# Three of a decoder step's modulation units move from the prompt attention's loop into the state-space tiles

## The chip, the core and the metric

One core of a Trainium2 chip runs one program: TensorE (PE, matrix products, with its weight loads shown as PEld), VectorE (DVE), ScalarE (ACT), GpSimd (POOL) and SyncE (SP), which issues most of the transfers. Each engine works through its own list in order and waits on semaphores for the others. Sixteen DMA engines carry data from the chip's memory. The metric is the device time of one execution, in microseconds.

## The reference

One step of a small decoder for two groups of tokens: one prompt of 256 tokens, and eight running sequences of 8 tokens each with 1024 cached tokens. Every layer is scaled and shifted by six vectors that come from a condition `c` (one row for the prompt and eight for the sequences):

```python
mod = jax.nn.silu(c) @ p['w_mod'][i] + p['b_mod'][i]      # w_mod: (2 layers, 1024, 6 * 1024)
sh1, sc1, g1, sh2, sc2, g2 = jnp.split(mod[:, None, :], 6, axis=-1)
hn = _rmsnorm(x, p['norm1_g'][i]) * (1.0 + sc1) + sh1
...
# layer 0: differential attention and an RWKV-7 state recurrence, side by side
S_t = S_{t-1} (diag(w_t) - kk_t (kk_t*a_t)^T) + v_t k_t^T ;  y_t = S_t r_t
out = jnp.concatenate([oa, ob], axis=-1) @ p['w_out_e'][j]
# then SwiGLU; layer 1: chunked spatial gating, then two of eight experts; a last norm
```

The modulation is small arithmetic on large weights: nine rows times 1024 x 6144, for two layers. Layer 0 needs its first two vectors (sh1, sc1) at once. The other ten are first needed behind the mixers, so their products can stand in many places.

## The kernel before

Sequences run in stages that the engines enter one after the other. The core does the input projection, then **prompt attention**, **sample attention**, the **state-space mixer**, the output projection, and the rest (SwiGLU, layer 1, experts).

**A modulation unit** makes one of the twelve vectors for all nine rows. Its weights are four chunks of 1 MiB, that is 4 MiB. Four engines do it in turn:

- `mod_tensor` (line 332 on) waits until the unit before it is finished (`mod_ready`), then for each of the four chunks until it has landed, and does eight products on it (line 340). After the last product it waits for ScalarE and turns the result with two transposes (line 346).
- `mod_scalar` (line 350 on) waits for all four chunks' products and copies the row out of PSUM (line 352).
- `mod_vector` (line 356 on) waits for the transposes and adds the bias in eight small steps (line 362), after which `mod_ready` is counted up.

Two units (0 and 1 of `G_MOD0`) open the program, back to back. The other ten (0 to 9 of `G_MOD1`) are placed by hand: 0 ahead of the prompt attention's loop, 1 to 3 one in each turn of that loop, 4 behind it, 5 in the preparation of the state-space mixer (`rwkv_prep_*`), 6 to 9 behind the four state-space tiles.

**The ring.** Weights go through `ring`, four slots of one chunk each, so exactly one unit fits. SyncE's `load_weights` (from line 2467) issues a chunk's load (line 2477) when the chunk that had the slot has been read (`chunk_done`). The key pages of the sample attention are issued by the same list: `first_keys` (first sequence) stands in it ahead of the last four chunks of the first `N_MOD_ATTN`, `other_keys` behind them, and `other_keys` also waits for the end of the prompt attention.

**Prompt attention** handles a pair of heads a turn, in two query blocks. VectorE finds the maxima from the scores (lines 794 to 801). Then ScalarE takes the exponentials (833). VectorE makes the masked queries of the next pair (786) and normalises the weights (811 to 820). TensorE turns them (769), does the next pair's scores (758) and multiplies by the values (779). The unit stands at the end of the turn on all three engines: on TensorE behind the value products, on ScalarE behind the next pair's exponentials, and on VectorE behind the next pair's maxima and ahead of the queries of the pair that follows.

**State-space mixer.** Four tiles, two for the prompt (128 tokens each) and two for the sequences (32 tokens each). `rtile_scalar` opens each with three exponentials (line 1376). VectorE then scales the tile's operands (1269) and TensorE turns them (1415). A tile is a long chain of small products and element steps, ending with VectorE's write of `yT` (1365). TensorE starts the tile's unit when `yT` is written. Because each engine's list is in order, ScalarE's copy for the unit stands ahead of the next tile's exponentials. Behind the last tile come the closing steps `rwkv_post_*` (1565 to 1612) and the output projection (458).

Of the kernel before, what the change touches and what calls it, by code (L numbers as in the profile page):

```python
# [52 lines left out]
SH1, SC1, G1, SH2, SC2, G2 = (KT * i for i in range(6))  # L53

N_MOD_A, N_MOD_B = 2 * 4, 10 * 4
N_MOD_ATTN = 5 * 4
N_IN_E, N_OUT_E, N_GU, N_DN = 13, 4, FT, 8
N_IN_O, N_OUT_O, N_EXP = 16, 8, 12
G_MOD0 = 0
# [1 line left out]
G_MOD1 = G_IN_E + N_IN_E  # L61
# [104 lines left out]
def program(nc, ctx, a, o):  # L166
# [3 lines left out]
    def sem(name):  # L170
        return ctx.enter_context(nc.semaphore(name))
# [145 lines left out]
    def three_passes(out, w, x, first, last):  # L317
# [8 lines left out]
    silu_ready, modrow_ready, mod_turned, mod_ready = (  # L326
        sem("silu_ready"), sem("modrow_ready"), sem("mod_turned"), sem("mod_ready"))
# [21 lines left out]
    def mod_scalar(act, g0, u, unit):  # L349
        act.wait_ge(chunk_done, RING * u + (g0 + RING + DONE0))  # L350
        act.wait_ge(mod_ready, unit + 1)
        nc.scalar.activation(modrow[:, :], ps[:, 5, 0:2 * P], ACT.Copy).then_inc(chunk_read, 4)
        act.drain().then_inc(modrow_ready, 1)
# [786 lines left out]
    def rwkv_prep_scalar(act):  # L1140
        act.drain()
        nc.scalar.activation(sub_sq[:, :, :], mixT[:, 0:4, :], ACT.Square).then_inc(sub["sq"], 1)
        act.wait_ge(rp["lora"], 1)
        act.wait_ge(kv_stored, 32)
        for j in range(4):
            nc.scalar.activation(cumprev[:, j, :], ps[:, j, 0:T], ACT.Sigmoid, bias=w0c[:, j:j + 1])
        for j in range(4):
            last = nc.scalar.activation(aval[:, j, :], ps[:, 4 + j, 0:T], ACT.Sigmoid,
                                        bias=a0c[:, j:j + 1])
        last.then_inc(rp["sig"], 1)  # L1150
        act.wait_ge(rp["kk_sum"], 1)
        nc.scalar.activation(kk_rows, ps[:, 0, 0:T], ACT.Sqrt).then_inc(rp["kk_root"], 1)
        act.wait_ge(sub["var"], 1)
        nc.scalar.activation(sub_rows, sub_rows, ACT.Sqrt).then_inc(sub["root"], 1)
        mod_scalar(act, G_MOD1, 5, 7)

    def rwkv_prep_tensor(pe):
        pe.wait_ge(rp["gates"], 1)
        pe.wait_ge(rwkv_in, 64)
        pe.wait_ge(mod_ready, 7 + 1)  # L1160
        for par in range(2):
            pe.wait_ge(sa_act[par].sem, sa_act[par].at("ms", NB // 2 - 1))
        for j in range(4):
            nc.tensor.matmul(ps[:, j, 0:T], waup[0:64, j * P:j * P + P], xb[0:64, 12, :],
                             start=True, stop=True)
        for j in range(4):
            mm = nc.tensor.matmul(ps[:, 4 + j, 0:T], waup[64:P, j * P:j * P + P], xb[64:P, 12, :],
                                  start=True, stop=True)
        mm.then_inc(rp["lora"], 1)
        pe.wait_ge(rp["kk_sq"], 1)  # L1170
        pe.wait_ge(rp["sig"], 1)
        head_sums(tmpR, 0).then_inc(rp["kk_sum"], 1)
        pe.wait_ge(sub["sq"], 1)
        head_sums(sub_sq, 4).then_inc(sub["sum"], 1)
        mod_tensor(pe, G_MOD1, 5, 7)
        pe.wait_ge(rp["kk_scale"], 1)
        head_cast(kk_rows, 0).then_inc(rp["kk_cast"], 1)
        pe.wait_ge(sub["scale"], 1)
        pe.wait_ge(rp["kk_read"], 1)
        head_cast(sub_rows, 0).then_inc(sub["cast"], 1)  # L1180

    def rwkv_prep_vector(dve):
        dve.wait_ge(rwkv_in, 64)
        dve.wait_ge(sa_pe[1].sem, sa_pe[1].at("F", NB // 2 - 1))
        for j in range(4):
            nc.vector.tensor_scalar(kk[:, j, :], xk[:, j, :], kkc[:, j:j + 1], None, ALU.mult)
        dve.drain()
        nc.vector.tensor_tensor(tmpR[:, :, :], kk[:, :, :], kk[:, :, :], ALU.mult
                                ).then_inc(rp["kk_sq"], 1)
        nc.vector.memset(S9[:, 0, :], 0.0)  # L1190
        nc.vector.memset(Sbd[:, :, :], 0.0)
        nc.vector.memset(ATm[:, :, :], 0.0)
        dve.wait_ge(rp["sig"], 1)
        flat = "p j t -> p (j t)"
        for j in range(4):
            nc.vector.tensor_scalar(kmod[:, j, :], aval[:, j, :], 1.0, kac[:, j:j + 1],
                                    ALU.subtract, ALU.mult)
        dve.wait_ge(rp["kk_root"], 1)
        nc.vector.tensor_scalar(kk_rows, kk_rows, 1e-12, None, ALU.max)
        dve.drain()  # L1200
        nc.vector.reciprocal(kk_rows, kk_rows).then_inc(rp["kk_scale"], 1)
        dve.wait_ge(sub["sum"], 1)
        nc.vector.tensor_scalar(sub_rows, ps[:, 4, 0:T], 1.0 / DV, RMS_EPS, ALU.mult,
                                ALU.add).then_inc(sub["var"], 1)
        nc.vector.tensor_tensor_scan(cum[:, :, :].rearrange(flat), scan_keep,
                                     cumprev[:, :, :].rearrange(flat), 0.0, ALU.mult, ALU.add)
        dve.drain()
        nc.vector.tensor_tensor(cumprev[:, :, :], cum[:, :, :], cumprev[:, :, :], ALU.subtract)
        nc.vector.scalar_tensor_tensor(kmod[:, :, :].rearrange(flat), kmod[:, :, :].rearrange(flat),
                                       1.0, xk[:, :, :].rearrange(flat), ALU.add, ALU.mult)  # L1210
        dve.wait_ge(sub["root"], 1)
        nc.vector.reciprocal(sub_rows, sub_rows).then_inc(sub["scale"], 1)
        dve.wait_ge(rp["kk_cast"], 1)
        nc.vector.tensor_tensor(kk[:, :, :], kk[:, :, :], ps[:, 0:4, 0:T], ALU.mult
                                ).then_inc(rp["kk_read"], 1)
        dve.drain()
        nc.vector.scalar_tensor_tensor(nb[:, :, :].rearrange(flat), kk[:, :, :].rearrange(flat),
                                       -1.0, aval[:, :, :].rearrange(flat), ALU.mult, ALU.mult)
        dve.wait_ge(sub["cast"], 1)
        nc.vector.tensor_tensor(mixT[:, 0:4, :], mixT[:, 0:4, :], ps[:, 0:4, 0:T], ALU.mult  # L1220
                                ).then_inc(sub["done"], 1)
        dve.drain().then_inc(rp["prep"], 1)
        nc.vector.tensor_scalar(mixT[:, 0:4, :], mixT[:, 0:4, :], sgc, 1.0 - LAM_INIT, ALU.mult,
                                ALU.mult)
        mod_vector(dve, 7)


    PER = ["turn"] + [f"{x}{h}" for x in ("s1", "s2", "s3", "s4", "s5", "s6", "s7", "s8")
# [354 lines left out]
    def rwkv_post_vector(dve):  # L1583
# [27 lines left out]
        dve.drain()  # L1611
        nc.vector.tensor_tensor(yT, yT, gg[:, :, :], ALU.mult).then_inc(mix_ready, 1)

    def rwkv_scalar(act):
        rwkv_prep_scalar(act)
        for part in range(2):
            with act.Fori(0, 2) as i:
                rtile_scalar(act, part, i)
                mod_scalar(act, G_MOD1, i + (6 + 2 * part), i + (8 + 2 * part))
        rwkv_post_scalar(act)  # L1620

    def rwkv_vector(dve):
        rwkv_prep_vector(dve)
        dve.drain().then_inc(r_dve, RD0)
        with dve.Fori(0, 2) as i:
            rtile_vector(dve, 0, i)
            mod_vector(dve, i + 8)
        nc.vector.memset(st[:, :, :], 0.0)
        dve.drain()
        with dve.Fori(0, 2) as i:  # L1630
            rtile_vector(dve, 1, i)
            mod_vector(dve, i + 10)
        rwkv_post_vector(dve)

    def rwkv_tensor(pe):
        rwkv_prep_tensor(pe)
        for part in range(2):
            with pe.Fori(0, 2) as i:
                rtile_tensor(pe, part, i)
                pe.wait_ge(r_dve, rdve[part].at("yt", i))  # L1640
                mod_tensor(pe, G_MOD1, i + (6 + 2 * part), i + (8 + 2 * part))
        rwkv_post_tensor(pe)


# [920 lines left out]
    def _(act):  # L2565
# [14 lines left out]
        mod_scalar(act, G_MOD1, 0, 2)  # L2580
        with act.Fori(0, 3) as j:
            pattn_scalar(act, j, True)
            mod_scalar(act, G_MOD1, j + 1, j + 3)
        pattn_scalar(act, 3, False)
        mod_scalar(act, G_MOD1, 4, 6)
        sattn_newvalues(act, 0, 0)
        sattn_exp(act, 0, 0)
        sattn_scalar(act, 0, True, True)
# [40 lines left out]
    def _(dve):  # L2629
# [22 lines left out]
        mod_vector(dve, 2)  # L2652
        with dve.Fori(0, 3) as j:
            pattn_vector(dve, j, True)
            mod_vector(dve, j + 3)
        pattn_vector(dve, 3, False)
        for par in range(2):
            sattn_queries(dve, par, 0)
        mod_vector(dve, 6)
        sattn_max(dve, 0, 0)  # L2660
        sattn_weights(dve, 0, 0)
        with dve.Fori(0, NB // 2 - 1) as i:
# [19 lines left out]
    def _(pe):  # L2682
# [14 lines left out]
        mod_tensor(pe, G_MOD1, 0, 2)  # L2697
        with pe.Fori(0, 3) as j:
            pattn_tensor(pe, j, True)
            mod_tensor(pe, G_MOD1, j + 1, j + 3)  # L2700
        pattn_tensor(pe, 3, False)
        mod_tensor(pe, G_MOD1, 4, 6)
        sattn_scores(pe, 0, 0)
        pe.wait_ge(mod_ready, 7 + 1)
        sattn_tensor(pe, 0, True, True)
        with pe.Fori(1, NB // 2 - 1) as i:
            sattn_tensor(pe, i, False, True)
# [100 lines left out]
```

## Time and profile before

| | |
|---|---|
| median of 3 runs (lowest to highest) | 1756.62 us (1755.41 to 1758.41) |
| the profiled execution: its own time | 1756.74 us |
| the profiled execution: its span, first to last instruction | 1754.4 us |
| prompt attention's loop and its last pair, from the trace | about 173 to 248 us |
| sample attention | about 248 to 356 us |
| state-space mixer | about 356 to 719 us |
| mean granted clock of TensorE | 0.884 of full speed |
| mean transfer rate | 183 GB/s |

The span is what lies between the first and the last instruction; 2.3 us of the execution's time lie around it. A row of the timeline gives the start and the duration of a merged group of instructions. In brackets it says how long the engine was idle before the group and what ended that. TensorE works in fp32 here, so that one product appears as two records.

### The profile page before, as it was taken

Reading aid. Unit: us, or ns where it says so; the run is one execution under the profiler, and the core shown is the slowest. Engines: PE = TensorE matmul, PEld = TensorE weight load, DVE = VectorE, ACT = ScalarE, POOL = GpSimd, SP = SyncE. Lnnn points to the kernel's source line nnn. Section 1 sums busy time; section 2 is a strip of 40 time slices with the busy share of each in tenths; the row PEclk is TensorE's granted clock in tenths of the full one; section 3 lists DMA queues with packets and bytes.
Section 4 is the critical chain, followed back from the end, with each engine's and each line's share of the span. In section 5 each row is a group of like instructions: output and inputs, shape, how many; then the busy total and the mean of one; then the engine's idle time right before and its main releaser. Section 6 shows DMA issues by size and latency. Waiting matters only on the chain.

```text
span 1754.4 us, 28598 instructions
## 1 busy us (share of the span) xinstructions
PE 1504.4 (86%) x11093; PEld 1352.1 (77%) x11093; DVE 1034.0 (59%) x1341; ACT 649.9 (37%) x733; POOL 168.6 (10%) x119
## 2 busy tenths in 40 slices
PE   3796559859696977789999989999699999999993
PEld 2795335428595866479999979899499999999993
DVE  3555554263434535455544655757588888788785
ACT  2102222222120211134433222533466776677761
POOL 1101003300000000010005420315100000000000
PEclk9898779867685767889999989999699999999996
DMA  8344689920202021224444343335278888888881
GB/s 345 105 158 165 222 306 329 379 96 1 97 0 96 1 96 62 108 76 157 151 162 165 116 179 121 120 112 182 99 279 324 298 304 305 318 301 300 315 299 64
DMA packets 48526, 320.88 MB, mean 183 GB/s; under 512 B 6016, under 2 KB 6160, under 8 KB 19344
## 3 DMA queue, kind: packets, MB, share of 16 engines
q1 hardware_dynamic: 41328, 292.53, 45.8%
q0 software_dynamic: 7136, 27.47, 4.4%
q8 instruction: 44, 0.72, 0.2%
q14 instruction: 18, 0.15, 0.0%
HBM read 315.59 MB, written 4.39 MB: 182 GB/s over the span
## 4 chain that ended last, share of the span: by engine, by line
PE 69%; DVE 11%; issue 9%; ACT 4%; DVEq 2%; DMA 2%; POOL 1%; ACTq 0%; SPq 0%; POOLq 0%
PE ps L320 31%; PE ps L1425 8%; PE ps L2244 4%; PE ps L2246 4%; PE ps L2245 4%; PE ps L340 2%; PE ps L2195 2%; PE ps L458 2%; ACT wexp L309 1%; PE ps L758 1%; PE ps L1415 1%; PE ps L949 1%; DVE hT L2377 1%; PE ps L386 1%; PE ps L2218 1%
## 5 line engine op out<-in xcount | busy, mean ns | idle before, releaser
L2164 DVE TENSOR_TENSOR wexp<-ring,wexp 128x2816 fp32r<-128x2816 f32 x98 | 302.9, 3091 | 65.5 <-ACT wexp L309 65.3
L320 PE MATMUL ps<-hx_hi,wsplit 128*128 128x320 f32 x1120 | 252.0, 314 | 22.8 <-DVE hx_lo L437 18.3
L309 ACT ACTIVATE wexp<-ring 128x2816 fp32r<-128x2816 f32 x98 | 250.8, 2560 | 27.3 <-PE ps L2246 27.2
L320 PEld LDWEIGHTS ps<-hx_hi,wsplit 128*128 128x128 f32 x1120 | 191.4, 192 | 23.6 <-issue 23.6
L320 PE MATMUL ps<-hx_lo,wsplit 128*128 128x320 f32 x560 | 175.5, 313 | 0.0
L2244 PE MATMUL ps<-wexp,xg_hi 128*128 128x352 f32 x512 | 168.4, 329 | 2.7 <-DVE xg_lo L2382 2.7
L2246 PE MATMUL ps<-wexp,xg_lo 128*128 128x352 f32 x512 | 165.3, 323 | 0.0
L2245 PE MATMUL ps<-wexp,xg_hi 128*128 128x352 f32 x512 | 165.0, 322 | 0.0
L1425 PE MATMUL ps<-arena 128*128 128x128 f32 (+1 forms) x960 | 142.4, 324 | 9.6 <-ACT arena L1382 8.9
L1425 PEld LDWEIGHTS ps<-arena 128*128 128x128 f32 (+1 forms) x960 | 138.0, 235 | 14.8 <-ACT arena L1382 10.5
L299 DVE TENSOR_TENSOR wsplit<-ring,wsplit 128x2048 fp32r<-128x2048 f32 (+1 forms) x49 | 115.2, 2352 | 30.7 <-ACT wsplit L309 30.1
L299 POOL TENSOR_TENSOR wsplit<-ring,wsplit 128x2048 fp32r<-128x2048 f32 (+1 forms) x18 | 94.4, 5246 | 373.7 <-ACT wsplit L309 373.7
L320 PE MATMUL ps<-wexp,he_hi 128*128 128x256 f32 x704 | 128.6, 285 | 0.0
L309 ACT ACTIVATE wsplit<-ring 128x2048 fp32r<-128x2048 f32 (+1 forms) x49 | 98.9, 2018 | 75.9 <-PE ps L320 67.2
L320 PEld LDWEIGHTS ps<-wexp,he_hi 128*128 128x128 f32 x704 | 109.6, 192 | 0.0
L320 PEld LDWEIGHTS ps<-hx_lo,wsplit 128*128 128x128 f32 x560 | 107.6, 192 | 0.0
L320 PE MATMUL ps<-wexp,he_lo 128*128 128x256 f32 x352 | 99.6, 283 | 0.0
L2244 PEld LDWEIGHTS ps<-wexp,xg_hi 128*128 128x128 f32 x512 | 96.7, 189 | 3.2 <-issue 3.1
L2245 PEld LDWEIGHTS ps<-wexp,xg_hi 128*128 128x128 f32 x512 | 97.2, 190 | 0.0
L2246 PEld LDWEIGHTS ps<-wexp,xg_lo 128*128 128x128 f32 x512 | 96.7, 189 | 0.0
L320 PE MATMUL ps<-hid_hi,wsplit 128*128 128x320 f32 x352 | 77.6, 309 | 0.0
L1275 DVE TENSOR_TENSOR arena<-ps,consts 128x512 f32<-128x512 f32 x48 | 30.2, 685 | 79.0 <-PE ps L1425 79.0
(387 smaller groups left out, 2710.5 us busy)
## 6 DMA issues: line engine op xcount, KB each, us to landing
ring<-in_exp_w SPq DMA_DIRECT2D x100, 1408.0 KB, 7.5
ring<-in_w_mod SPq DMA_DIRECT2D x48, 1024.0 KB, 7.9
ring<-in_ffn_gu SPq DMA_DIRECT2D x22, 1024.0 KB, 4.8
arena<-in_cache_v POOLq DMA_DIRECT2D x64, 256.0 KB, 5.7
arena<-in_cache_k SPq DMA_DIRECT2D x64, 256.0 KB, 5.9
ring<-in_w_in_o SPq DMA_DIRECT2D x16, 1024.0 KB, 4.9
ring<-in_w_in_e SPq DMA_DIRECT2D x13, 1024.0 KB, 4.8
ring<-in_ffn_down SPq DMA_DIRECT2D x8, 1408.0 KB, 5.9
```

The source lines that it names most:

```text
L299: eng.tensor_tensor(lo, slot_view(g0, k, kt, n), hi.bitcast(F32), ALU.subtract).then_inc(lo_ready, 1)
L309: return nc.scalar.activation(out, in_, ACT.Copy)
L320: mm = nc.tensor.matmul(out, u, v, start=first and p == 0, stop=last and p == 2)
L340: mm = nc.tensor.matmul(ps[32 * c:32 * c + 32, 5, 0:2 * P], cT[:, 2 * k + q, :], w[:, q, 256 * c:256 * c + 256], start=k + q == 0, stop=k ...
L458: mm = nc.tensor.matmul(ps[:, pbank(G_OUT_E, c) + t, 0:T], w[:, q, t * P:t * P + P], mixT[:, q, :], start=q == 0, stop=q == KT - 1)
L1275: nc.vector.tensor_tensor(heads4(dst), heads4(ps[:, b, :]), cst[mask].unsqueeze(1).to_broadcast([P, 4, P]), ALU.mult)
L1425: last = mm_(ps[:, b, k * n:k * n + n], lhsT, rhs, start=True, stop=True)
L2164: eng.tensor_tensor(lo, ring[:, expert_slot(j), :], hi.bitcast(F32), ALU.subtract).then_inc(lo_exp, 1)
L2195: mm = nc.tensor.matmul(ps[:, 6 + a, :], Psel[0:rows, n, :], h2[0:rows, n, cols], start=n == 0 and h2 is h2_hi, stop=n == 2 and h2 is h2_lo)
L2244: nc.tensor.matmul(out, xg_hi[:, q, :], hi[:, q, :], start=q == 0, stop=False)
L2245: nc.tensor.matmul(out, xg_hi[:, q, :], lo[:, q, :], start=False, stop=False)
L2246: mm = nc.tensor.matmul(out, xg_lo[:, q, :], hi[:, q, :], start=False, stop=q == KT - 1)
```

## The change

Units 1, 2 and 3 leave the loop of the prompt attention on TensorE, ScalarE and VectorE. All ten units keep their order, so each one behind that moves up. What was unit 4 behind the loop is now unit 1, and what was unit 5 in the preparation is now unit 2. The tiles do 3 and 4 behind the first, 5 and 6 behind the second, 7 behind the third, 8 behind the fourth, and 9 follows directly behind the loop of the last two tiles. Before, one unit stood behind each tile. So two units stand in a row behind tiles one, two and four, and one behind tile three. SyncE's list has `first_keys` after four chunks instead of after sixteen.

```diff
-N_MOD_ATTN = 5 * 4
+N_MOD_ATTN = 2 * 4
...
     def rwkv_prep_scalar(act):
...
-        mod_scalar(act, G_MOD1, 5, 7)
+        mod_scalar(act, G_MOD1, 2, 4)
...
+    MOD_TILES = (3, 7)
+
     def rwkv_scalar(act):
         rwkv_prep_scalar(act)
         for part in range(2):
             with act.Fori(0, 2) as i:
                 rtile_scalar(act, part, i)
-                mod_scalar(act, G_MOD1, i + (6 + 2 * part), i + (8 + 2 * part))
+                for y in range(2 - part):
+                    mod_scalar(act, G_MOD1, i * (2 - part) + (y + MOD_TILES[part]),
+                               i * (2 - part) + (y + MOD_TILES[part] + 2))
+        mod_scalar(act, G_MOD1, 9, 11)
         rwkv_post_scalar(act)
...
         with dve.Fori(0, 2) as i:
             rtile_vector(dve, 0, i)
-            mod_vector(dve, i + 8)
+            for y in range(2):
+                mod_vector(dve, i * 2 + (y + 5))
...
             rtile_vector(dve, 1, i)
-            mod_vector(dve, i + 10)
+            mod_vector(dve, i + 9)
+        mod_vector(dve, 11)
         rwkv_post_vector(dve)
...
                 pe.wait_ge(r_dve, rdve[part].at("yt", i))
-                mod_tensor(pe, G_MOD1, i + (6 + 2 * part), i + (8 + 2 * part))
+                for y in range(2 - part):
+                    mod_tensor(pe, G_MOD1, i * (2 - part) + (y + MOD_TILES[part]),
+                               i * (2 - part) + (y + MOD_TILES[part] + 2))
+        mod_tensor(pe, G_MOD1, 9, 11)
         rwkv_post_tensor(pe)
...
         with dve.Fori(0, 3) as j:
             pattn_vector(dve, j, True)
-            mod_vector(dve, j + 3)
         pattn_vector(dve, 3, False)
...
         with pe.Fori(0, 3) as j:
             pattn_tensor(pe, j, True)
-            mod_tensor(pe, G_MOD1, j + 1, j + 3)
         pattn_tensor(pe, 3, False)
-        mod_tensor(pe, G_MOD1, 4, 6)
+        mod_tensor(pe, G_MOD1, 1, 3)
```

ScalarE's list in the prompt attention is edited like the other two, and the preparation's three functions and one wait in the sample attention only get the new numbers.

TensorE at the end of the prompt attention's loop, before: the value products (L779), then the unit (L340, L346), then the branch that closes the loop (L2698).

```order
L779 MATMUL ps<-arena 64x128 x4
L332 REGISTER_ALU
L266 ISA
L336 ISA
L340 MATMUL ps<-ring,cT 32x256 x24
L266 ISA
L340 MATMUL ps<-ring,cT 32x256 x8
L346 MATMUL ps<-consts,modrow 128x128 x2
L2698 REGISTER_ALU
L2698 COMPARE_AND_BRANCH
L769 MATMUL ps<-consts,arena 128x128 x8
```

The same place after the change:

```order
L779 MATMUL ps<-arena 64x128 x4
L2706 REGISTER_ALU
L2706 COMPARE_AND_BRANCH
L769 MATMUL ps<-consts,arena 128x128 x8
```

The 32 products and two transposes are gone from the loop; what stands behind them is unchanged.

ScalarE at the end of the loop of the two prompt tiles, before: one copy for the unit (L352), then the branch, behind which the next tile's exponentials (L1376) stand.

```order
L350 ISA
L351 REGISTER_ALU
L352 ACTIVATE modrow<-ps 128x256
L1617 REGISTER_ALU
L1617 COMPARE_AND_BRANCH
```

After the change:

```order
L350 ISA
L351 REGISTER_ALU
L352 ACTIVATE modrow<-ps 128x256
L350 ISA
L351 REGISTER_ALU
L352 ACTIVATE modrow<-ps 128x256
L1619 REGISTER_ALU
L1619 COMPARE_AND_BRANCH
L1619 UNCONDITIONAL_BRANCH
L1619 ISA
L1376 ISA
```

A second copy stands between a tile and the next tile's exponentials.

TensorE behind the last tile, after the change (before, the rows of L340 and L346 behind the branch were not there): the unit inside the loop, the branch, the last unit, then the closing steps (L1565).

```order
L346 MATMUL ps<-consts,modrow 128x128 x2
L1645 REGISTER_ALU
L1645 COMPARE_AND_BRANCH
L340 MATMUL ps<-ring,cT 32x256 x32
L346 MATMUL ps<-consts,modrow 128x128 x2
L1565 MATMUL ps<-hT,consts 128x320 x4
```

The last unit now lies between the last tile and the closing steps.

## Rows read from the trace of the kernel before

**Rows 1.** The page: busy time by engine, and the chain that ended last.

```profile
PE 1504.4 (86%) x11093; PEld 1352.1 (77%) x11093; DVE 1034.0 (59%) x1341; ACT 649.9 (37%) x733; POOL 168.6 (10%) x119
PE 69%; DVE 11%; issue 9%; ACT 4%; DVEq 2%; DMA 2%; POOL 1%; ACTq 0%; SPq 0%; POOLq 0%
```

**Rows 2.** Timeline of VectorE, 190 to 242: start, duration, line, work, [idle before <-ended by].

```profile
193.75 0.17 DVE L801 TENSOR_SCALAR small<-small 128x4 f32<-128x4 f32 x1
...
199.38 1.14 DVE L786 TENSOR_SCALAR arena<-arena,consts 128x256 f32 x4 [0.45 <-issue]
...
215.02 0.17 DVE L801 TENSOR_SCALAR small<-small 128x4 f32<-128x4 f32 x1
218.38 1.53 DVE L362 TENSOR_SCALAR modT<-ps,bmod 128x9 f32 x8 [3.18 <-PE ps L346]
220.32 1.14 DVE L786 TENSOR_SCALAR arena<-arena,consts 128x256 f32 x4 [0.42 <-issue]
...
235.84 0.17 DVE L801 TENSOR_SCALAR small<-small 128x4 f32<-128x4 f32 x1
...
240.69 0.18 DVE L811 RECIPROCAL small<-small 128x4 f32<-128x4 f32 x1
```

**Rows 3.** Timeline of ScalarE around 238, the third turn's unit.

```profile
238.03 0.36 ACT L352 ACTIVATE modrow<-ps 128x256 f32<-128x256 f32 x1
```

**Rows 4.** Timeline of TensorE in the prompt attention.

```profile
160.26 5.97 PE L758 MATMUL ps<-arena 128*128 128x256 f32 x16 [9.86 <-DVE arena L786]
...
205.58 5.44 PE L758 MATMUL ps<-arena 128*128 x16
...
211.81 3.66 PE L340 MATMUL ps<-ring,cT 128*32 128x256 f32 x64
```

**Rows 5.** Timeline of all engines behind tile one, and TensorE behind tile two.

```profile
461.66 5.41 PE L340 MATMUL ps<-ring,cT 128*32 128x256 f32 x64 [2.27 <-DVE hT L1365]
...
467.28 0.39 ACT L352 ACTIVATE modrow<-ps 128x256 f32<-128x256 f32 x1 [25.21 <-PE ps L340]
...
468.48 1.41 DVE L362 TENSOR_SCALAR modT<-ps,bmod 128x9 f32 x8 [7.15 <-PE ps L346]
...
543.99 5.21 PE L340 MATMUL ps<-ring,cT 128*32 128x256 f32 x64 [2.27 <-DVE hT L1365]
```

**Rows 6.** SyncE's weight loads behind tile one, then tile two: durations ns, first and last start.

```profile
L2477 SPq DMA_DIRECT2D ring<-in_w_mod x4: 333/333/333, 463.8 to 467.3; - x4
...
L2477 SPq DMA_DIRECT2D ring<-in_w_mod x4: 332/332/333, 546.1 to 549.4; - x4
```

**Rows 7.** The last of those loads, tile one then two: KB, us from issue to landing.

```profile
ring<-in_w_mod SPq DMA_DIRECT2D x1, 1024.0 KB, 9.0
...
ring<-in_w_mod SPq DMA_DIRECT2D x1, 1024.0 KB, 9.5
```

**Rows 8.** Busy time by microsecond behind tile one; last columns: TensorE's granted clock, DMA share, GB/s.

```profile
470.00:471.00 1.00, 0.00 (x0) 0.00 (x0) 0.00 (x0) 1.00 (x3) 0.00 (x0) 1.00 1.11 467
...
475.00:476.00 1.00, 1.00 (x7) 1.00 (x6) 0.00 (x0) 0.00 (x0) 0.00 (x0) 0.50 0.18 74
```

**Rows 9.** Timeline of TensorE at the program's start, where two units stand back to back.

```profile
20.59 3.66 PE L340 MATMUL ps<-ring,cT 128*32 128x256 f32 x64
...
28.86 4.21 PE L340 MATMUL ps<-ring,cT 128*32 128x256 f32 x48 [3.49 <-DVE modT L362]
34.29 1.07 PE L340 MATMUL ps<-ring,cT 128*32 128x256 f32 x16 [1.22 <-DMA ring<-in_w_mod]
```

**Rows 10.** Timeline: last value products of the prompt attention, and the page loads behind them.

```profile
245.99 1.88 PE L779 MATMUL ps<-arena 128*64 128x128 f32 x12
...
248.63 70.16 SPq L868 DMA_DIRECT2D arena<-in_cache_k  x56
```

**Rows 11.** Timeline: the output projection's weight loads, and the projection.

```profile
692.48 3.75 SPq L2477 DMA_DIRECT2D ring<-in_w_out_e  x4
...
719.40 5.83 PE L458 MATMUL ps<-hT,ring 128*128 128x320 f32 x11 [6.40 <-DVE hT L1612]
```

More of the change, by code:

```diff
@@ L1159, in rwkv_prep_tensor @@
         pe.wait_ge(rwkv_in, 64)
-        pe.wait_ge(mod_ready, 7 + 1)
+        pe.wait_ge(mod_ready, 4 + 1)
         for par in range(2):
@@ L1174, in rwkv_prep_tensor @@
         head_sums(sub_sq, 4).then_inc(sub["sum"], 1)
-        mod_tensor(pe, G_MOD1, 5, 7)
+        mod_tensor(pe, G_MOD1, 2, 4)
         pe.wait_ge(rp["kk_scale"], 1)
@@ L1224, in rwkv_prep_vector @@
                                 ALU.mult)
-        mod_vector(dve, 7)
+        mod_vector(dve, 4)
     PER = ["turn"] + [f"{x}{h}" for x in ("s1", "s2", "s3", "s4", "s5", "s6", "s7", "s8")
@@ L2582, in _ @@
             pattn_scalar(act, j, True)
-            mod_scalar(act, G_MOD1, j + 1, j + 3)
         pattn_scalar(act, 3, False)
-        mod_scalar(act, G_MOD1, 4, 6)
+        mod_scalar(act, G_MOD1, 1, 3)
         sattn_newvalues(act, 0, 0)
@@ L2658, in _ @@
             sattn_queries(dve, par, 0)
-        mod_vector(dve, 6)
+        mod_vector(dve, 3)
         sattn_max(dve, 0, 0)
@@ L2699, in _ @@
             pattn_tensor(pe, j, True)
-            mod_tensor(pe, G_MOD1, j + 1, j + 3)
         pattn_tensor(pe, 3, False)
-        mod_tensor(pe, G_MOD1, 4, 6)
+        mod_tensor(pe, G_MOD1, 1, 3)
         sattn_scores(pe, 0, 0)
-        pe.wait_ge(mod_ready, 7 + 1)
+        pe.wait_ge(mod_ready, 4 + 1)
         sattn_tensor(pe, 0, True, True)
```

## The prediction

> **What bounds the kernel now.** The page comes first: TensorE is busy for 86% of the span and holds 69% of the chain that ended last [rows 1]. That share is a mean over stages, and the two stages that this change touches are chains through three engines rather than stages of a full TensorE. So I read the timelines of VectorE and TensorE in the prompt attention, then all engines behind the first state-space tile, and last SyncE's loads and the transfer rate there. In each of them the reader should look for one thing: which wait ends last.
>
> In the prompt attention a unit's products take 3.66 us on TensorE at full clock, and most of that lies beside VectorE's maxima. It does not all hide. VectorE finishes the maxima at 215.19 (215.02 + 0.17), then stands idle for 3.18 us until the unit's transposes are done, adds the bias for 1.53 us, and only at 220.32 makes the queries with which the next pair starts [rows 2]. The unit holds up the turn.
>
> Behind a tile nothing lies beside the unit. TensorE starts it when the tile's result is written, ScalarE and VectorE were idle for 25.21 and 7.15 us before their parts [rows 5], and the next tile's exponentials stand behind ScalarE's copy. Meanwhile the ring is refilled: the first of four loads leaves at 463.8, the last at 467.3, and that one takes 9.0 us [rows 6, 7]. Nobody needs those chunks for a whole tile, so this costs nothing before.
>
> **Removed: three units in the loop.** From the end of the maxima to the next work of the turn it takes 199.38 - 193.92 = 5.46, 220.32 - 215.19 = 5.13 and 240.69 - 236.01 = 4.68 us [rows 2]. Some of it stays: the branch gap before the queries, 0.45 and 0.42 us [rows 2], and something like 0.3 us (an estimate from those two) where the loop is left. That leaves 5.0 + 4.7 + 4.4 = 14.1 us. What is late next? The reciprocals need ScalarE's exponentials. In the third turn those are over by 238.03, when the unit's copy starts [rows 3]. The second block's reciprocal would be wanted about 2 us behind the first block's, at 236.3 + 2.05 = 238.4 (236.3 is the end of the maxima plus 0.3; the step of 2.05 us is an estimate from the length of that chain in the trace), so ScalarE is just in time. In the first two turns the queries add 1.1 us of slack. TensorE's scores are the other candidate. They take 5.44 us in a turn and took 5.97 us after an idle time of 9.86 us [rows 4]. Without a unit TensorE has a longer idle time in each turn, so the scores may go back toward the longer value; VectorE starts on their first half, so I take 0.1 us a turn, 0.3 in all. **Gain: 13.8 us**, between 12 (all of the 0.53 us in each turn is lost) and 15.3 (5.46 + 5.13 + 4.68, no gap stays).
>
> Is the gain passed on? The pages of the sample attention leave at 248.63, right after the value products end at 247.87 (245.99 + 1.88) [rows 10], so they are bound to the end of the prompt attention and move with it. The unit that stays behind the loop now has its chunks long before. The first sequence's pages now stand behind four chunks on SyncE's list instead of sixteen, and for the four chunks behind the pages a whole loop without a unit is left. Cost of that reordering: nothing, under cover of the loop's 60 us.
>
> **Added: a second unit behind tiles one, two and four.** Call the two units A and B. The ring holds one unit, so B's chunks can only be loaded as A's are read. That is just what the loads behind a tile show today for the chunks of the next tile: the fourth lands at 467.3 + 9.0 = 476.3 behind tile one and at 549.4 + 9.5 = 558.9 behind tile two [rows 6, 7]. Transfers run at 467 GB/s in the middle of this and stop within the microsecond from 475 [rows 8], so it is transfer time and no wait. B's last eight products follow, 1.07 us as in the start of the program [rows 9]: B ends at 477.4 and 560.0. A ends at 461.66 + 5.41 = 467.1 and 543.99 + 5.21 = 549.2 [rows 5]. What follows A today (copy, transposes, bias, exponentials) then follows B, so the pair costs 10.3 and 10.8 us more than the single unit. B's other condition, that A's bias has been added, is met at 468.48 + 1.41 = 469.9 [rows 5] and is long over. The program's start confirms the picture: the second of two adjacent units waits for a transfer and its products end 34.29 + 1.07 - 20.59 = 14.8 us after the first one's began [rows 9]; for tile one that would give 476.4 and, with its slower first chunk, about 477.
>
> Behind tile four the loads of today are the output projection's, from 692.48 [rows 11], at the same spacing; I take the mean, 10.5 us. Those four loads move behind B. They are needed at 719.40 + 10.5 and leave by about 706, so they have twice the 9.0 us they take. Behind tile three nothing changes. **Cost: 10.3 + 10.8 + 10.5 = 31.6 us.** Bounds for one pair: 9.0 us if B's products need no more time behind the last landing, 12.1 us if the loads that B's own first chunks release share the engines with its last chunk for 1.6 us more (the time for which the fourth chunk's remainder is still under way when such a load could start, about 473.5 to 475.2).
>
> The Trainium skill, "DMA: Bandwidth & Descriptors", section "Where 436 GB/s comes from", says that the memory side, about 358 GB/s, limits loads into SBUF. By that page 4 MiB would take 11.7 us instead of some 10 us, which would add about 1.7 us to each pair and bring the forecast to about 1780 us. The trace disagrees (467 GB/s in a microsecond of these loads), and the sum goes by the trace.
>
> **Sum.** 31.6 - 13.8 = +17.8 us on the profiled execution's own 1756.74 us (span 1754.4 and 2.3 us around it) gives 1774.5; the median of the runs, 1756.62, lies 0.1 below it, so I forecast **1774.4 us**, or 1.0% slower.
>
> **Rivals.**
> 1. *The next loads share with B's last chunk.* B's first chunk frees its slot near 472, and a load issued then runs beside B's fourth. For it: the same queue and engines. Against it: at the start of the program such loads follow too, and the second unit still ended 14.8 us after the first began. Up to 1.6 us a pair, 4.8 in all: 1779 us.
> 2. *B is bound by the handover and not by the transfer.* Then it costs what lies between two units' starts, 28.86 - 20.59 = 8.3 us [rows 9]; 3 x 8.3 - 13.8 = +11: 1768 us. Against it: the 1.22 us wait for the ring in the same rows.
> 3. *TensorE's clock takes part of the gain.* The scores run at half clock (1.2 GHz) until they have kept the engine busy for a while. If without a unit they never leave it, VectorE waits for their second half too. I put that at 1 us a turn, twice the 0.53 us by which the two rows of the scores differ, of which neither ran wholly at the low clock (an estimate): gain 11 us, 1777 us. Against it: after 9.86 us of idle time they still took only 5.97 us [rows 4]. The Trainium skill, "TensorE: Matmul & The Clock Gate", section "What's actually happening", has the low state as the default that activity lifts. By it the removal of products from a loop can slow those that stay, which is this rival.
> 4. *Not slower: B runs beside the next tile.* A tile opens with exponentials and scaling, and TensorE has nothing to do in them; if B fell in there it would cost little. Three pairs have to cost under 13.8 us, so the point is 4.6 us a pair. With B wholly hidden, 1743 us. Against it: ScalarE's list has B's copy ahead of the tile's exponentials, and B's chunks are not there before 476.3.
>
> That the change does not do what its short title says is partly so: the last pair stands behind tile four and not tile three. The number of added second units is three either way, so the sum is the same.
>
> **How the numbers follow.** Forecast 0.75 (own range 1770 to 1778), rival 1 0.10, rival 2 0.05, rival 3 0.05, rival 4 0.03, and 0.02 for a mix that comes out within 3.5 us of before. About 0.2%, 3.5 us, is what a measurement can tell from no change here. The range is 1768 to 1780: it takes in the forecast and rivals 2 and 3 whole, and rival 1 up to its end. Faster 0.03, same 0.02, slower 0.95.
>
> **What would show it.** In the timeline of VectorE the turns of the prompt attention should be some 16 us long instead of 21, with no L362 in them. Page loads should leave near 235. Behind tiles one, two and four, two groups of L340 should stand, the second cut by a wait for the ring, and it should end 15 to 16 us after the first began. Behind tile three all should be as before. From the output projection on, everything should be 17 to 18 us late and otherwise alike. I would be wrong if the second group does not wait for a transfer, if the queries of a turn still start 5 us behind the maxima, or if the sample attention grows by what the prompt attention loses.

## The result: 17.5 us slower, as forecast

| | before | changed |
|---|---|---|
| median (lowest to highest) | 1756.62 us (1753.85 to 1758.45, 5 runs) | 1774.14 us (1767.10 to 1778.81, 5 runs) |
| ratio, 95% interval | | 1.0098 (1.0076 to 1.0120) |
| profiled execution: time, span | 1756.74, 1754.4 us | 1778.81, 1777.0 us |

The forecast was 1774.4 us. The profiled execution of the changed kernel happens to be the longest of its five, 4.7 us above the median; later profiles of both kernels stand in the table by stage.

In the page of the changed kernel, the busy time by engine and the chain that ended last hardly differ from [rows 1]. One part of them does: in the last line, the chain by line, a transfer (`DMA ring<-in_w_mod`) now holds 2%.

```profile
PE 1516.9 (85%) x11093; PEld 1354.4 (76%) x11093; DVE 1033.2 (58%) x1341; ACT 649.5 (37%) x733; POOL 168.5 (9%) x119
PE 68%; DVE 12%; issue 9%; ACT 4%; DMA 3%; DVEq 3%; POOL 1%; SPq 0%; POOLq 0%; ACTq 0%
PE ps L320 30%; PE ps L1425 8%; PE ps L2254 4%; PE ps L2256 4%; PE ps L2255 4%; PE ps L340 2%; PE ps L2205 2%; DMA ring<-in_w_mod 2%; PE ps L458 2%; ACT wexp L309 1%; PE ps L1415 1%; PE ps L949 1%; PE ps L758 1%; DVE hT L2387 1%; PE ps L386 1%
```

The timeline of VectorE in the changed kernel's prompt attention answers to [rows 2]. Line 801 ends the maxima of a pair, line 786 makes the next queries, and line 811 begins the normalising.

```profile
192.76 0.17 DVE L801 TENSOR_SCALAR small<-small 128x4 f32<-128x4 f32 x1
193.30 1.14 DVE L786 TENSOR_SCALAR arena<-arena,consts 128x256 f32 x4 [0.37 <-issue]
...
208.94 0.17 DVE L801 TENSOR_SCALAR small<-small 128x4 f32<-128x4 f32 x1
209.47 1.14 DVE L786 TENSOR_SCALAR arena<-arena,consts 128x256 f32 x4 [0.36 <-issue]
...
224.69 0.17 DVE L801 TENSOR_SCALAR small<-small 128x4 f32<-128x4 f32 x1
224.88 0.18 DVE L811 RECIPROCAL small<-small 128x4 f32<-128x4 f32 x1
```

The queries now start 0.37 us behind the maxima where they had started 5 us behind. A turn lasts 209.47 - 193.30 = 16.2 us; it was 20.9 us.

The timeline of TensorE, ScalarE and VectorE behind tile one of the changed kernel answers to [rows 5].

```profile
446.47 5.58 PE L340 MATMUL ps<-ring,cT 128*32 128x256 f32 x64 [2.27 <-DVE hT L1365]
...
452.26 0.38 ACT L352 ACTIVATE modrow<-ps 128x256 f32<-128x256 f32 x1 [25.36 <-PE ps L340]
...
455.38 1.07 PE L340 MATMUL ps<-ring,cT 128*32 128x256 f32 x16 [2.21 <-DVE modT L362]
457.82 1.93 PE L340 MATMUL ps<-ring,cT 128*32 128x256 f32 x16 [1.37 <-DMA ring<-in_w_mod]
460.26 1.94 PE L340 MATMUL ps<-ring,cT 128*32 128x256 f32 x16 [0.51 <-DMA ring<-in_w_mod]
462.72 1.71 PE L340 MATMUL ps<-ring,cT 128*32 128x256 f32 x16 [0.53 <-DMA ring<-in_w_mod]
...
464.64 0.38 ACT L352 ACTIVATE modrow<-ps 128x256 f32<-128x256 f32 x1 [12.00 <-PE ps L340]
...
466.99 1.67 ACT L1376 ACTIVATE arena<-arena 128x512 f32 x3
```

Unit A takes 5.58 us, as long as a single unit (5.2 to 5.7 us in the three profiles of the kernel before). Unit B is cut in four by the ring: three of its four chunks are waited for, and it ends at 464.43, which is 12.4 us behind A's end at 452.05. The next tile's exponentials stand behind B's copy.

### The profile page after: what moved, and what is told of

It reads as the page before. It is cut to its first block, busy times and chain, and to the rows that moved or that the text cites. A ratio compares the mean times of both kernels' runs of the same rounds, so it can differ in the third digit from the quotient of the medians.

```text
span 1777.0 us, 28567 instructions
## 1 busy us (share of the span) xinstructions
PE 1516.9 (85%) x11093; PEld 1354.4 (76%) x11093; DVE 1033.2 (58%) x1341; ACT 649.5 (37%) x733; POOL 168.5 (9%) x119
## 4 chain that ended last, share of the span: by engine, by line
PE 68%; DVE 12%; issue 9%; ACT 4%; DMA 3%; DVEq 3%; POOL 1%; SPq 0%; POOLq 0%; ACTq 0%
PE ps L320 30%; PE ps L1425 8%; PE ps L2254 4%; PE ps L2256 4%; PE ps L2255 4%; PE ps L340 2%; PE ps L2205 2%; DMA ring<-in_w_mod 2%; PE ps L458 2%; ACT wexp L309 1%; PE ps L1415 1%; PE ps L949 1%; PE ps L758 1%; DVE hT L2387 1%; PE ps L386 1%
## 5 line engine op out<-in xcount | busy, mean ns | idle before, releaser
L1425 PE MATMUL ps<-arena 128*128 128x128 f32 (+1 forms) x960 | 146.1, 330 | 9.6 <-ACT arena L1382 8.9
L1425 PEld LDWEIGHTS ps<-arena 128*128 128x128 f32 (+1 forms) x960 | 141.2, 239 | 15.2 <-ACT arena L1382 10.3
L340 PE MATMUL ps<-ring,cT 128*32 128x256 f32 x768 | 64.0, 494 | 25.3 <-DVE modT L362 9.4
```

The source lines that it names most:

```text
L340: mm = nc.tensor.matmul(ps[32 * c:32 * c + 32, 5, 0:2 * P], cT[:, 2 * k + q, :], w[:, q, 256 * c:256 * c + 256], start=k + q == 0, stop=k ...
L1425: last = mm_(ps[:, b, k * n:k * n + n], lhsT, rhs, start=True, stop=True)
```

## Where the time went, by stage

The starts of certain TensorE groups cut each profile into stages: the first unit behind the input projection (L340), the unit behind the prompt attention's loop, the unit of the preparation, the output projection (L458), and the end of the span. The table is worked out from these starts and from the span, in us, and can be off by 0.1; the last three columns are the sample attention with the preparation's beginning, the preparation and tiles, and all that follows. Three profiles each of the kernel before and of the changed one, and one of each experiment, are in it.

| profile | prompt attention | sample attention | state-space mixer | rest |
|---|---|---|---|---|
| before | 81.6 | 120.7 | 350.9 | 1035.0 |
| before_look1 | 81.6 | 118.8 | 349.4 | 1035.1 |
| before_look2 | 81.6 | 118.7 | 349.6 | 1034.9 |
| after | 67.0 | 121.1 | 389.2 | 1034.7 |
| after_again | 66.5 | 113.6 | 387.5 | 1034.4 |
| after_look3 | 66.6 | 116.6 | 387.0 | 1035.3 |
| e1_gain_alone | 66.9 | 116.5 | 349.6 | 1035.2 |
| e2_no_fetch | 66.6 | 116.1 | 374.8 | 1034.2 |
| e3_loads_held | 66.6 | 116.3 | 387.6 | 1034.9 |
| e4_filled | 66.5 | 116.0 | 385.5 | 1034.1 |
| e5_bias_late | 66.1 | 119.6 | 350.7 | 1035.0 |
| e6_bias_late_units_first | 66.2 | 117.0 | 324.3 | 1033.4 |

By the means of three, the change gives 14.9 us in the prompt attention and costs 37.9 us in the mixer, 12.6 us for each of three pairs. Of the 37.9 us, 36.5 are the pairs themselves: from A's start to B's end the nine pairs took 16.5 to 19.6 us, mean 17.5, where a single unit took 5.4. Another 1.7 us is the third tile, which took 65.2 us in two of the three profiles of the changed kernel (see below) and 62.5 to 62.7 us in the third and in all three of the kernel before. The rest of the program does not notice. The sample attention is the stage that varies from execution to execution, and most of the 4.7 us by which the first profile stood above its median lies there (121.1 against 113.6 and 116.6).

## Experiments

Four runs repeat known kernels, for the table above.

> The changed kernel once more, as the yardstick for the three beside it. Its first profiled execution was 22 us longer than the one of before, while its median was 17.5 us longer. Theory: about 3 us of that is chance in how long the tiles take (the third tile took 2.6 us more at a granted clock of 0.68 instead of 0.69), and the change itself costs three times 11 to 12.5 us behind the tiles less about 14.5 us in the prompt attention: 1774 us again, plus 16 to 20 us. Rival: the tiles themselves got slower by the change; then the third tile is 2 to 3 us longer again in this profile.

Measured: 1773.78 us against 1755.38 us, ratio 1.0110 (1.0092 to 1.0128), or 18.4 us more. The third tile took as long as in the first profile: 624.30 - 559.15 = 65.2 us from its transposes to its unit, where the kernel before had 62.5. That the tile was 2.6 us longer in both speaks for the rival. But the third profile of the changed kernel, after_look3, has 62.5 us (560.61 to 623.10), and e3, with the same pair ahead of that tile, 62.6 us (563.31 to 625.93). So a pair does not always lengthen the tile. In the six profiles with a pair ahead of this tile it was long in two (e2 has 62.7 us, e4 61.6 us), in the five with one unit ahead (the three of the kernel before, e1 and e5) in none. Chance explains that, and so would a pair that makes the long form more likely; these profiles do not tell the two apart. At most it is 1.7 us of the 37.9.

> The kernel before, for another profile. Between the unit ahead of the sample attention and the unit in the preparation (the starts of two groups of L340) its first profile had 120.7 us; six profiles of kernels without units in the prompt attention's loop had 113.6 to 121.1, mean 116.6. Theory (chance: page arrival and TensorE's clock differ from execution to execution): 114 to 121 us here as well, most likely 116 to 118. Rival (the empty loop also shortens the sample attention by 3 us): 119 to 121 us again.

> The kernel before, for a further profile. The same two theories: by chance anywhere between 114 and 121 us, or 119 to 121 us again if the empty loop is what shortens this stage. The rest, from the preparation's unit to the output projection, 350 to 351.5 us by both.

> The changed kernel, for a third profile. Theory: from the preparation's unit to the output projection 387 to 389 us, as in the two so far, that is 36 to 38 us more than before; the sample attention anywhere between 114 and 121 us. Rival (the empty loop shortens the sample attention): under 117 us.

Measured: 1754.08, 1754.49 and 1774.12 us in all; sample attention 118.8, 118.7 and 116.6 us, mixer 349.4, 349.6 and 387.0 us. The mixers of the kernel before lie 0.4 to 0.6 us under the 350 to 351.5 that was expected. The mixer's difference is settled all the same: it is 36.1 to 39.8 us for any two of the profiles. That of the sample attention is not settled. Three profiles of the kernel before had 118.7 to 120.7 us, and seven of kernels without units in the loop 113.6 to 121.1, mean 116.6. 118.8 and 118.7 us lie just under the rival's 119 to 121, and inside the first theory's 114 to 121 but above its most likely 116 to 118. The late-bias kernels below, which have the units in the loop, had 119.6 and 117.0. A shortening by 2 to 3 us may be there; it is not shown.

### The gain by itself

```diff
-N_MOD_A, N_MOD_B = 2 * 4, 10 * 4
+N_MOD_A, N_MOD_B = 2 * 4, 7 * 4
...
+                mod_scalar(act, G_MOD1, i + (3 + 2 * part), i + (5 + 2 * part))
...
+                mod_tensor(pe, G_MOD1, i + (3 + 2 * part), i + (5 + 2 * part))
```

> The prompt attention's half of the change alone: the loop has no unit, one unit stands behind each tile as before, and the last three units (the last three vectors of layer 1) are not made at all, zeros stand in for them. Theory of the record (14.1 us less 0.3): 13.8 us faster than before, 1743 us; by the turns of the changed kernel's profile 14.8 us, 1742 us. Rival (the clock takes part of it): 11 us, 1746 us. Rival (the sample attention gives it back, since its page loads bind): under 5 us, over 1751 us.

Measured: 1738.98 us against 1755.38 us, ratio 0.9912 (0.9900 to 0.9925), 16.4 us less. Of this 14.7 us are in the prompt attention by the table, more than the 13.8 of the record's theory. Nothing is given back in the sample attention (116.5 us against 118.7 to 120.7), so both rivals fall. Against the changed kernel beside it, 1773.78 us, the three added second units cost 34.8 us in all by the medians. By the table the mixer differs by 37.4 to 39.6 us; the sample attention, which varies, lies between the two figures.

### What binds the second unit

The second unit of the first two pairs reads the chunks that the first one used; `hold` keeps the first unit from releasing them.

```diff
+            if not hold:
+                mm.then_inc(chunk_done, 1)
+            elif k == 3:
+                mm.then_inc(held, 1)
...
+                    mod_tensor(pe, G_MOD1, i + 3, i * 2 + 5, hold=True)
+                    mod_tensor(pe, G_MOD1, i + 3, i * 2 + 6)
```

> The changed kernel, but the second unit of the first two pairs multiplies the chunks that the first unit has left in the ring, so it waits for no transfer (two of the vectors then repeat others); the third pair is as in the changed kernel. Theory (transfer binds the second unit): its products start about 2.2 us after the transposes, run without a gap and end about 12.6 us after the first unit's began instead of 18; 5 us saved in each of two pairs, 10 us less than the changed kernel, about 1764 us. Rival (the handover binds, and the transfer is under it): within 2 us of the changed kernel.

Measured: 1760.13 us, 13.7 us less than the changed kernel beside it (ratio to before 1.0041, 1.0024 to 1.0057). The timeline of TensorE behind tile one (the products stand in line 342 there):

```profile
442.07 5.25 PE L342 MATMUL ps<-ring,cT 128*32 128x256 f32 x64 [2.27 <-DVE hT L1375]
450.49 3.66 PE L342 MATMUL ps<-ring,cT 128*32 128x256 f32 x64 [2.12 <-DVE modT L372]
```

Without the transfer B runs in one piece at full clock and ends 454.15 - 447.32 = 6.8 us behind A, where with the transfer it was 12.4 us. In the second pair it is 6.5 us, where the three profiles of the changed kernel have 10.9 to 12.2. The theory expected 10 us less than the changed kernel; by the table the mixer has 13.1 us less. The two pairs give 11.5 of them, and the third tile 1.6 more (62.7 us against a mean of 64.3). So a second unit costs about 6.8 us by the handover (copy, transposes, bias, its own products) and 5 to 6 us by the ring that holds one unit. The second part is the price of adjacency. The rival, that the handover alone binds, falls.

### Do the next loads share with the pair's last chunk?

```diff
+        for first, after in ((2, 5), (5, 7), (7, 10)):
+            phase(G_MOD1 + 4 * first, 4 * (after - first), a["w_mod"], N_MOD_A + 4 * first)
+            sp.wait_ge(chunk_done, G_MOD1 + 4 * after + DONE0)
```

> The changed kernel, but behind each pair SyncE issues the next four loads only when the whole pair has been read, so that nothing runs beside the second unit's chunks. Theory (rival 1 of the record: those loads share the engines with the pair's last chunks): the last chunk lands 1.0 to 1.6 us earlier in each pair, 3 to 5 us less than the changed kernel, 1770 us. Rival (the transfers are served in order of issue, and the late landing has another reason, the cold start of the first unit's products): no change beyond 1 us.

Measured: 1775.65 us, ratio to before 1.0124 (1.0105 to 1.0142); the changed kernel beside it had 1.0110 (1.0092 to 1.0128). Nothing was gained. The fourth load of a pair, changed kernel behind tile one, then this kernel behind tile two (KB, us from issue to landing):

```profile
ring<-in_w_mod SPq DMA_DIRECT2D x1, 1024.0 KB, 10.4
```

```profile
ring<-in_w_mod SPq DMA_DIRECT2D x1, 1024.0 KB, 9.7
```

In this kernel the three took 9.8, 9.7 and 9.6 us, in the three profiles of the changed one 10.4, 10.1, 8.7, then 12.0, 9.9, 8.9, then 9.9, 8.7, 10.4 us, and behind single units in e1 10.1 to 10.5. The sharing as such is there: in the changed kernel 0.4 to 1.4 MB of the next chunks had moved before a pair's fourth chunk had landed, in this kernel less than 0.1. But the last products of a pair start 15.7 us behind A's start on average in both. Holding the next loads back takes the spread out, perhaps (the 12.0 us belong to the pair with the 1.4 MB), but it does not make the mean earlier; rival 1 of the forecast is not what made the pairs dearer.

### Does the clock matter in the second unit?

```diff
+    def fill(n):
+        for _ in range(n):
+            nc.tensor.matmul(ps[:, 6, 0:2 * P], ident, consts[:, 0:2 * P], start=True, stop=True)
...
+        if filled:
+            fill(4)
...
+            if filled and k < 3:
+                fill(3)
```

> The changed kernel with idle products on constants that nobody reads: four ahead of the second unit of each pair and three behind each of its first three chunks, to keep TensorE's clock at its high level. Theory (part of the cost of a pair is that its last chunk's products run at 1.2 GHz, 1.93 us instead of 1.07): the second unit ends 0.9 us earlier in each pair, and the following step finds a fast TensorE: 2 to 4 us less than the changed kernel, about 1771 us. Rival (transfer alone, and the fillers get in the way): no change or up to 2 us more.

Measured: 1773.18 us against 1755.43 us, ratio 1.0108 (1.0088 to 1.0128), which is what the changed kernel has. TensorE behind tile one (the unit's products stand in line 346, the fillers in 331):

```profile
443.07 5.34 PE L346 MATMUL ps<-ring,cT 128*32 128x256 f32 x64 [2.27 <-DVE hT L1373]
...
457.30 1.07 PE L346 MATMUL ps<-ring,cT 128*32 128x256 f32 x16 [0.51 <-DMA ring<-in_w_mod]
458.30 1.56 PE L331 MATMUL ps<-consts 128*128 128x256 f32 x6
459.79 1.07 PE L346 MATMUL ps<-ring,cT 128*32 128x256 f32 x16
```

The fillers did keep the clock up: each chunk's products take 1.07 us and not 1.93. But the last chunk's products did not start earlier: 16.7, 16.0 and 15.9 us behind A's start in the three pairs, where the changed kernel had 15.7 on average. In the first and third pair the fourth chunk landed late (11.0 and 10.3 us from issue). In the second it had landed 0.9 us before, and the products stood behind the fillers, with which a chunk takes 2.49 us. From A's start to B's end the pairs took 17.3 us on average against 17.5. The mixer is 385.5 us against 387.0 to 389.2, 1.5 to 3.6 us less in one profile, and the median does not confirm it; the 2 to 4 us of the theory are not shown. The last chunk's products lose 0.86 us a pair to the low clock, and it was not recovered. What the steps behind them lose was not measured apart.

### The gain without the cost

The unit's bias on VectorE is moved behind its copy of the values, in the kernel before; all units stay where they were.

```diff
         nc.vector.tensor_copy(Vst[:, :, :], Vtok[:, :, ds(j * P, P)]).then_inc(pa_dve.sem, 1)
+        mod_vector(dve, j + 2)
...
-        mod_vector(dve, 2)
         with dve.Fori(0, 3) as j:
             pattn_vector(dve, j, True)
-            mod_vector(dve, j + 3)
```

> The kernel before, with all units where they were, but in the prompt attention VectorE adds a unit's bias in the next turn, behind its copy of the values, where it waits for the scores anyway. Theory (the unit cost the loop only VectorE's wait for the transposes and its eight steps, since that stood ahead of the queries): the turns get as short as in the changed kernel, 14 to 15 us less than before, about 1742 us, with nothing added in the tiles. Rival (the unit's products on TensorE hold up the turn as well): the transposes delay the next turn's, and only 5 to 10 us are gained.

Measured: 1740.33 us against 1755.43 us, ratio 0.9911 (0.9890 to 0.9931), 15.1 us less. VectorE in one turn:

```profile
193.49 0.17 DVE L801 TENSOR_SCALAR small<-small 128x4 f32<-128x4 f32 x1
194.59 1.14 DVE L786 TENSOR_SCALAR arena<-arena,consts 128x256 f32 x4 [0.92 <-issue]
...
199.94 1.16 DVE L362 TENSOR_SCALAR modT<-ps,bmod 128x9 f32 x8
204.51 1.41 DVE L794 SCALAR_TENSOR_TENSOR arena<-arena,consts,ps 128x512 f32<-128x512 f32 x2 [3.41 <-PE ps L758]
```

The eight bias steps lie where VectorE waits for the scores; 3.41 us of that wait are left. A turn takes 16.4 us with the unit in it, as against 16.2 us without. The prompt attention as a whole takes 66.1 us, against 66.5 to 67.0 in the changed kernel. The unit itself, products and transposes, cost this loop next to nothing. What cost 5 us a turn was the place of its last step in VectorE's list.

### The same for the tiles

On top of that, the unit is moved from the end of a tile to its beginning on TensorE, behind the exponentials on ScalarE and behind the scaling on VectorE, and TensorE waits for the bias before it writes the unit's PSUM bank again.

```diff
+                pe.wait_ge(r_dve, rdve[part].base + i * len(rdve[part].names))
+                mod_tensor(pe, G_MOD1, i + (6 + 2 * part), i + (8 + 2 * part))
                 rtile_tensor(pe, part, i)
-                pe.wait_ge(r_dve, rdve[part].at("yt", i))
-                mod_tensor(pe, G_MOD1, i + (6 + 2 * part), i + (8 + 2 * part))
```

> The same, and the four units of the tiles moved from each tile's end to the next tile's beginning: TensorE does the products while ScalarE takes the exponentials and VectorE scales the operands, whose lists have the unit's copy and bias behind that work. Theory (a unit behind a tile costs its full length only because the other engines' lists stand still for it): 6 us saved at tiles two and three, 3 at tile four, 6.5 behind the last, 0.5 lost at the first: about 21 us less than with the late bias alone, 1721 us. Rival (the products then delay the tile's own transposes by as much): under 8 us.

Measured: 1716.45 us against 1755.43 us, ratio 0.9775 (0.9751 to 0.9800): 39.0 us less than before, 23.9 less than with the late bias alone, and 57 us under the changed kernel. All engines at the start of tile two:

```profile
442.43 1.28 ACT L1378 ACT_TABLE_LOAD   x1 [19.38 <-DVE hT L1367]
442.64 5.53 PE L340 MATMUL ps<-ring,cT 128*32 128x256 f32 x64 [2.28 <-DVE hT L1367]
443.72 1.67 ACT L1378 ACTIVATE arena<-arena 128x512 f32 x3
...
445.55 2.50 DVE L1270 TENSOR_TENSOR arena<-arena 128x512 f32<-128x512 f32 x4 [3.25 <-ACT arena L1378]
...
448.85 0.44 PE L346 MATMUL ps<-consts,modrow 128*128 128x128 f32 x2 [0.68 <-ACTq L353]
449.12 1.91 PE L1418 MATMUL ps<-consts,arena 128*128 128x128 f32 x16
```

The exponentials start beside the products and no longer behind them, the tile's transposes start 449.12 - 442.64 = 6.5 us behind the unit's start instead of 474.44 - 461.66 = 12.8 us before (the start of L1415 in the kernel before is 474.44), and they run in 1.91 us at a granted clock of 1.00, right behind the unit's work. In the kernel before, TensorE had waited 6.25 us for VectorE ahead of them, and they took 3.67 us. The row of TensorE's timeline there, which is the same group of transposes at tile two:

```profile
474.44 3.67 PE L1415 MATMUL ps<-consts,arena 128*128 128x128 f32 x16 [6.25 <-DVE arena L1272]
```

It shows both of what the old order cost at the tile's beginning: the wait, and the transposes at about half the speed behind it (granted clock 0.50). From the start of the unit to the transposes, tile two takes 6.3 us less, tile three 5.7 and tile four 2.7. From the last write of `yT` to the output projection it is 6.4 us less, and ahead of tile one 0.4 more. That is 20.7 us in all and close to the 6, 6, 3, 6.5 and 0.5 us that were expected. From the transposes to `yT` the four tiles took another 5.9 us less, about what the transposes gained (1.91 us each instead of 3.67, in the fourth tile 3.15), for which the theory had no term. The profiled execution, 1710.59 us, lies 5.9 us under its median, so its stages are those of a short execution.

## Why the prediction was right, and which terms were off

**The loop's gain: right in mechanism, 1.1 us small.** 14.9 us against 13.8. The queries followed the maxima by 0.37 us as the step said. The clock's part, taken as 0.3 us, did not show: the scores took 6.17 and 4.93 us in the two turns without a unit ahead (4.87 and 5.54 us in after_again), around the 5.44 us of [rows 4], and VectorE waited 4.54 and 4.12 us for them, where it had waited 4.54 and 4.41. The gaps that stay were 0.37, 0.36 and 0.02 us, 0.4 less in all than the 1.17 that the step had kept. Where the last 0.4 lies was not traced. Rival 3 falls in the profile and with e1.

**The gain is passed on: right.** The page loads left at 232.87, 15.8 us earlier than in [rows 10]; 1.1 us of that lies ahead of the prompt attention, which began that much earlier in this profile. The sample attention gave nothing back and may have given 2 to 3 us more, for which the forecast had no term.

**The pair's cost: right in mechanism, 1.7 us small each.** The step took the fourth load's landing from two rows and added eight products at full clock. Measured from A's start to the start of B's last products, nine pairs in three profiles had 14.5 to 17.6 us, mean 15.7; the step had 476.3 - 461.66 = 14.6 and 14.9. So B's last products started 0.9 us later on average. Of this, 0.6 is the time from issue to landing, 9.9 us on average against 9.0 and 9.5 [rows 7]: two samples stood for a spread of 8.7 to 12.0 us. The third set of four loads in the trace of the kernel before, which the step did not use, took 10.5 us, and single units in e1 had 10.1 to 10.5, so such late landings are no property of a pair. And the last products took 1.6 to 1.9 us in all nine pairs, not the 1.07 us of [rows 9]: TensorE had worked for 1 to 2 us of each 2.5, and the granted clock was back at 0.50 by then (0.61 on average over the 1.71 us shown above). That is another 0.8 us. The two make the 12.2 us that a pair takes beyond a single unit (10.5 + 0.9 + 0.8). The 12.6 us by the mixer's difference hold in addition the third tile's 1.7 us, spread over three pairs, less small differences. The bounds of 9.0 and 12.1 us for a pair did not hold the mean, and by the step's own rows the lower one should have been 9.2 (476.3 - 467.1). The dearer transfer that the forecast set aside did not come either: from 454 to 464, in the first pair of the first profile, loads ran at 401 GB/s.

**Sum.** The forecast had 31.6 - 13.8 = 17.8 us. By the means of three profiles it is 37.9 - 14.9 - 2.3 = 20.7, less 0.6 at the ends: 20 us; the medians say 17.5 and 18.4. So the total was met closer than its terms, and that is luck: a cost too small by 6.3 us was offset by two gains too small by 3.4 us, and the medians lie 2 us under the profiles. About 0.5 us of those 2 lies outside the span, where an execution of the kernel before has 2.3 us and one of the changed kernel 1.8. Why the rest differs stays open; three profiles of each kernel do not resolve 2 us in a stage that varies by 7.

**The rivals.** Rival 1 (sharing) took place and did not decide it: e3. Rival 2 (handover instead of transfer) is refuted by e2: without the transfer the second unit cost 6.8 us and not 12.4. Rival 3 did not show. Rival 4 (not slower, since B would run beside the next tile) failed for the reason given, ScalarE's list. e6 shows what that reason is worth: with the lists in the other order a unit does run beside a tile's opening.

## What to carry to other kernels

Before moving a small piece of work out of a loop, look which of its steps holds the loop up. Here it was the last one, on the engine with the idle time, in the wrong place of that engine's list: moving that one step gave the whole gain (15 us) with no cost elsewhere. A piece whose weights fill the whole ring must not stand next to a second such piece, for then the second waits for a refill: 5 to 6 us here on top of 6.8. At a boundary between stages, put the filler behind the next stage's first steps in each engine's list and not ahead of them: that took 26 us from the mixer in the profile (350.7 to 324.3 us; 23.9 us by the medians) with the same products, transposes and copies.

## What the runs showed of the hardware

- Products that came in short groups with gaps ran mostly at the low clock. Where B waited for each chunk, the last eight products took 1.6 to 1.9 us in nine of nine pairs, at a granted clock of 0.50 (1.2 GHz) for most or all of it, and 1.07 us at 1.00 with fillers in the gaps. It does not go one way only: in e3 they were back at 1.07 us in two of three pairs.
- Four loads of 1 MiB issued within 4 us: in the nine pairs the first landed 4.7 to 5.1 us after its issue and the fourth 8.7 to 12.0 us. A step that rests on one or two such landings should carry 1 to 2 us of spread.
- A load that was issued while others were under way took longer: the first load of the next unit took 7.1 to 10.1 us behind the first two pairs in the changed kernel's profiles, and 4.8 and 5.1 us in e3, where the loads before it had landed. The loads ahead of it did not land later on average.
